# Prompt attention: the causal mask as a TensorE matmul, queries scaled and negated at eviction, the row maximum as one minimum

## What was changed

The constants for the mask change sign, and ScalarE copies the identity and the mask once into an fp32r tile. The query chunks are multiplied by -SC (the negated softmax scale) as ScalarE evicts them, so the scores in PSUM are already scaled and negated. TensorE adds the mask to the diagonal 128 columns of each group by a matmul of identity and mask that accumulates onto the scores. VectorE's mask addition, maximum and scaling become one minimum, which is the exponential's bias as it stands. The compressed branch and the sample's queries are adapted to the new sign and scale.

```diff
@@ constants
-    put("causal", np.where(p[None, :] > p[:, None], NEG, 0.0))
+    put("causal", np.where(p[None, :] > p[:, None], -NEG, 0.0))
...
-    put("cmpbias", np.where((i * 16 + 31 <= t) & (i < 31), 0.0, NEG))
+    put("cmpbias", np.where((i * 16 + 31 <= t) & (i < 31), 0.0, -NEG))
@@ tiles
+        maskr = work_r[:, :, :].rearrange("p c t -> p (c t)")[:, ybase + PAST:ybase + PAST + 2 * P]
@@ ScalarE
+            act.activation(maskr[:, 0:P], ident, ACT.Copy).then_inc(S("mask_set"), 1)
+            act.activation(maskr[:, P:2 * P], C("causal"), ACT.Copy).then_inc(S("mask_set"), 1)
...
-                    evict(g, halves(big[:, k, :]), accp[g % 4])
+                    evict(g, halves(big[:, k, :]), accp[g % 4], -SC if Q <= k < Q + 4 else 1.0)
...
-                    act.activation(pcm, pcm, ACT.Exp, scale=SC).then_inc(S("pc_exp"), 1)
+                    act.activation(pcm, pcm, ACT.Exp, scale=-1.0).then_inc(S("pc_exp"), 1)
...
-                                   bias=pst[:, u % 2, 1, g:g + 1], scale=SC,
+                                   bias=pst[:, u % 2, 1, g:g + 1], scale=-1.0,
@@ VectorE
-                        dve.tensor_copy(qbd[rows, :].rearrange("p (b g c t) -> p b g c t", g=2, c=4, t=4)[:, :, g, c, :],
-                                        sample(big[rows, Q + c, TP:T]))
+                        dve.tensor_scalar(qbd[rows, :].rearrange("p (b g c t) -> p b g c t", g=2, c=4, t=4)[:, :, g, c, :],
+                                          sample(big[rows, Q + c, TP:T]), -1.0 / SC, None, ALU.mult)
...
-            link(dve.tensor_reduce(pcs[:, 0, :], pc3, AXX, ALU.max))
+            link(dve.tensor_reduce(pcs[:, 0, :], pc3, AXX, ALU.min))
...
-                diag = ps[:, bank:bank + 2, qt * P:n]
-                link(dve.tensor_tensor(diag, diag, C("causal").unsqueeze(1).to_broadcast([P, 2, P]), ALU.add))
-                link(dve.tensor_reduce(pst[:, u % 2, 0, :], ps[:, bank:bank + 2, 0:n], AXX, ALU.max))
-                dve.tensor_scalar(pst[:, u % 2, 1, :], pst[:, u % 2, 0, :], -SC, None, ALU.mult).then_inc(S("pa_max"), 1)
+                dve.tensor_reduce(pst[:, u % 2, 1, :], ps[:, bank:bank + 2, 0:n], AXX, ALU.min).then_inc(S("pa_max"), 1)
@@ TensorE, p_scores
                 if u >= 2:
                     pe.wait_ge(S("pa_exp"), 2 * (u - 1))
+                else:
+                    pe.wait_ge(S("mask_set"), 2)
                 for g in range(2):
                     rows = slice(64 * g, 64 * g + 64)
-                    last = mm(ps[:, 2 * (u % 2) + g, 0:n], big[rows, Q + c, qt * P:qt * P + P],
-                              big[rows, (KSL, KWI)[br], 0:n], True, True)
+                    mm(ps[:, 2 * (u % 2) + g, 0:n], big[rows, Q + c, qt * P:qt * P + P],
+                       big[rows, (KSL, KWI)[br], 0:n], True, False)
+                for g in range(2):
+                    last = mm(ps[:, 2 * (u % 2) + g, qt * P:n], maskr[:, 0:P], maskr[:, P:2 * P], False, True)
                 last.then_inc(S("pa_sc"), 1)
```

More of the change, by code:

```diff
@@ L790, in evict_y, with evict @@
                     w_hi(last + 2)
-            def evict(g, out, src):
+            def evict(g, out, src, scale=1.0):
                 acc_done(act, g)
-                act.activation(out, src, ACT.Copy).then_inc(drained[g % 4], 1)
+                act.activation(out, src, ACT.Copy, scale=scale).then_inc(drained[g % 4], 1)
             act.wait_ge(S("xs_loaded"), 16)
```

## The computation

```python
def gqa_attend(q, k, v, mask):
    s = jnp.einsum('btgod,bsgd->bgots', qg, k).astype(jnp.float32) * (dh ** -0.5)
    s = jnp.where(mask, s, NEG_INF)
    p = jnp.where(mask, jax.nn.softmax(s, axis=-1), 0.0)
    o = jnp.einsum('bgots,bsgd->btgod', p.astype(v.dtype), v)
...
o_nsa = gate[..., 0:1] * o_cmp + gate[..., 1:2] * o_slc + gate[..., 2:3] * o_win
```

## Baseline

| what | value |
|---|---|
| time, median of 3 | 1891.04 us (1890.7 to 1891.56) |
| span of the profiled execution | 1886.2 us |
| PE busy over the span | 1784.0 us (95%) |
| DVE busy over the span | 933.4 us (49%) |
| ACT busy over the span | 689.7 us (37%) |
| 220 to 240 us, inside the stage: PE, DVE, ACT busy | 18.80, 18.35, 15.51 us of 20.00 |
| granted TensorE clock, 200 to 262 us | 1.00 |
| granted TensorE clock, 180 to 200 us | 0.74 |

### Profiler output for the unedited kernel

One profiled execution on the slowest core, in us unless ns is written; L12 is line 12 of the kernel. 1 busy time (PEld: TensorE's weight loads), 2 busy tenths in 40 slices (PEclk: granted clock), 3 DMA queues, 4 the chain that ended last, 5 costly groups with the idle time before them and its releaser, 6 DMA issues.

```text
span 1886.2 us, 32191 instructions
## 1 busy us (share of the span) xinstructions
PE 1784.0 (95%) x13639; PEld 1631.4 (86%) x13639; DVE 933.4 (49%) x1392; ACT 689.7 (37%) x1158; POOL 209.9 (11%) x198
## 2 busy tenths in 40 slices
PE   5998987899999999999999998899999999999996
PEld 4786555698977999999999998898969999999996
DVE  5894974447442644444312766646433644444223
ACT  2113754555234432222222428545244422222221
POOL 2451003221210000000000010113001000000000
PEclk9998999999999999999999999999999999999998
DMA  7897018745461122222222222536432222222221
GB/s 260 337 391 282 1 68 325 289 169 177 169 257 46 56 90 89 89 89 83 87 85 92 62 81 72 186 110 236 164 128 90 65 82 87 89 89 87 83 92 67
DMA packets 59656, 254.75 MB, mean 135 GB/s; under 512 B 10224, under 2 KB 10624, under 8 KB 45904
## 3 DMA queue, kind: packets, MB, share of 16 engines
q1 hardware_dynamic: 40320, 135.39, 21.9%
q0 software_dynamic: 14656, 109.53, 14.5%
q10 hardware_dynamic: 4576, 8.34, 1.2%
HBM read 244.89 MB, written 12.68 MB: 137 GB/s over the span
## 4 chain that ended last, share of the span: by engine, by line
PE 83%; DVE 9%; ACT 3%; DMA 3%; issue 1%; POOL 1%; SPq 0%; DVEq 0%; ACTq 0%; POOLq 0%
PE ps L1684 80%; PE ps L2018 2%; DMA mc<-in_cmpv,idx 1%; DVE small L1341 1%; DVE wring_r L1215 1%; ACT whi_r L723 1%; DVE work L1351 1%; DVE work L1170 1%; ACT work L923 1%; DMA big<-in_slck,idx 1%; DVE x L1175 1%; DVE mc L1645 1%; PE ps L1931 0%; DMA big<-in_mem 0%; DMA cst<-in_const 0%
## 5 line engine op out<-in xcount | busy, mean ns | idle before, releaser
L1684 PE MATMUL ps<-work_r,whi_r 128*128 128x272 f32 x4352 | 754.9, 290 | 17.7 <-DVE wring_r L1215 7.7
L1684 PEld LDWEIGHTS ps<-work_r,whi_r 128*128 128x128 f32 x4352 | 628.3, 189 | 28.8 <-issue 11.6
L723 ACT ACTIVATE whi_r<-wring 128x1024 fp32r<-128x1024 f32 (+1 forms) x232 | 242.4, 1045 | 783.6 <-PE ps L1684 782.4
L1684 PE MATMUL ps<-work_r,wring_r 128*128 128x272 f32 x2432 | 508.6, 290 | 0.0
L1215 DVE TENSOR_TENSOR wring_r<-wring,whi_r 128x1024 fp32r<-128x1024 f32 (+1 forms) x232 | 281.2, 1212 | 417.0 <-ACT whi_r L723 416.8
L1684 PEld LDWEIGHTS ps<-work_r,wring_r 128*128 128x128 f32 x2432 | 383.4, 190 | 0.0
L1684 PE MATMUL ps<-mc_r,whi_r 128*128 128x272 f32 x1216 | 246.4, 288 | 0.0
L598 POOL TENSOR_TENSOR sums<-sums 128x544 f32<-128x544 f32 (+1 forms) x60 | 83.9, 1399 | 1084.3 <-ACT sums L677 1082.8
L1684 PE MATMUL ps<-big_r,whi_r 128*128 128x272 f32 (+1 forms) x960 | 193.9, 287 | 0.0
L1684 PEld LDWEIGHTS ps<-mc_r,whi_r 128*128 128x128 f32 x1216 | 189.1, 188 | 0.2
L1684 PEld LDWEIGHTS ps<-big_r,whi_r 128*128 128x128 f32 x960 | 151.4, 189 | 0.6 <-DVE wring_r L1215 0.4
(11 more groups left out here) (314 smaller groups left out, 1983.6 us busy)
## 6 DMA issues: line engine op xcount, KB each, us to landing
wring<-w_ffn SPq DMA_DIRECT2D x88, 512.0 KB, 3.7
wring<-w_down SPq DMA_DIRECT2D x32, 512.0 KB, 3.6
mc<-in_memk POOLq DMA_DIRECT2D x12, 1024.0 KB, 9.3
wring<-w_w_out SPq DMA_DIRECT2D x16, 512.0 KB, 3.8
wring<-w_mk SPq DMA_DIRECT2D x16, 512.0 KB, 3.6
wring<-w_mv SPq DMA_DIRECT2D x16, 512.0 KB, 3.7
wring<-w_xq SPq DMA_DIRECT2D x16, 512.0 KB, 3.7
wring<-w_xo SPq DMA_DIRECT2D x16, 512.0 KB, 3.7
```

Source lines behind the costliest of these rows:

```text
L723: act.activation(dst, src, ACT.Copy).then_inc(S("w_hi"), 1)
L1684: return pe.matmul(out, lhsT, rhs, start=start, stop=stop, **kw)
```

## Forecast, written ahead of the run

TensorE was taken to bound the attention stage: 1.3 to 1.9 us added against 0.6 gained per block, 3 to 5 us over four, less about 1 at the ends, so 2 to 4 us lost. Forecast 1893.5 us, range 1887 to 1898.

## Timing with the edit

The edit cost 0.64% of the run time.

The changed kernel takes 1904.99 us at the median (1902.21 to 1907.95) against 1891.3 us (1890.7 to 1892.65) for the kernel before in the same comparison. The ratio is 1.0064, 95% interval [1.0050, 1.0078]: slower by 0.64%. That lies above the range of 1887 to 1898 us. The forecast was a loss of about 2.5 us, with the highest chance on a time within 0.2%. The loss came, and was some five times as large.

A forecast was written before the change was run, and what follows sets the result against it.

The forecast's parts named there:

- TensorE, not VectorE, paces the stage: Prompt's causal attention branches: TensorE segments run end to end, so the up to 19 us gain from VectorE alone was rejected.
- the obvious sum: Attention stage: mask addition and small scaling leave VectorE, 13.7 and 5.4 us over 32 units, a gain up to 19 us.
- faster VectorE work is worth about 0.6 us of a 19.4 us block: Per block of eight units: relief of VectorE buys about 0.6 us, including a TensorE wait worth about 0.26 us.
- the loop of transposes, eviction and values holds 3.07 us whatever VectorE does: Within a block, after 240.17 us in the trace before: this loop keeps its 3.07 us regardless of VectorE's speed.
- The cost of the two mask matmuls, put at 0.24 to 0.34 us per unit, with five and a half of eight units exposed to it: TensorE in each unit: 0.12 to 0.17 us per added matmul, so 1.3 to 1.9 us per block.
- Treating all four blocks as equal, at the full clock: Whole attention stage: a net loss of 0.7 to 1.3 us per block, taken over four blocks as 3 to 5 us.
- the ends of the stage give back about 1 us: Start and end of the attention stage: about 1 us regained, leaving 2 to 4 us lost.

## Afterwards

### Why the prediction failed: the mask matmuls and the clock of the first block

**The main cause.** The 64 mask matmuls make the kernel slower, by lengthening a TensorE sequence that had little slack; about half of the loss falls in the stage's first block, where the clock also stayed at its lower level for longer. The prediction was 1893.5 us; the changed kernel took 1904.99 against 1891.3. With the mask put back on VectorE and everything else of the change kept, the kernel took 1892.03 us against 1891.58 (ratio 0.9998, 0.9983 to 1.0014); with only the mask matmuls added to the kernel before, 1908.52 against 1891.58. With the mask matmuls in all blocks but the first it was 1898.53 against 1891.58, a loss of 7.0 us. Nothing else in the change has a cost that these times show; one of up to 0.14%, some 3 us, could hide in the interval.

A block is eight units, measured from one output eviction to the next, and the first from the first exponential to the first output eviction. A full-clock block takes 19.41 us before and 20.91 in the changed kernel, the first block 24.0 and 30.1.

**That TensorE, not VectorE, paces the stage: right.** The prediction turned down the obvious sum, 19.1 us of VectorE work removed, because TensorE's segments started end to end. The strongest check is the kernel with the mask left out on both engines: 1891.97 us against 1891.58, no gain, although 13.7 us of VectorE work were gone without replacement. In the changed kernel VectorE waited 27.7 us for scores, and TensorE was busy for 40.00 us of a window of 40.

**That faster VectorE work is worth about 0.6 us of a 19.4 us block: half of that.** It was 0.33 us (19.41 to 19.08), at the one place where TensorE waited for VectorE. All of it came with the mask addition still in place, when only the small scaling was gone. With the addition left out as well the block stayed at 19.08, so once the scaling was gone the addition held up nothing. That the loop of transposes, eviction and values holds 3.07 us whatever VectorE does was right: it is 3.07 us with no mask at all, and 3.08 in the changed kernel (253.20 to 256.28).

**The cost of the two mask matmuls, put at 0.24 to 0.34 us per unit, with five and a half of eight units exposed to it: the price too low, the exposure a little high, the product right.** The next segment starts 0.37 us later (249.41 to 249.78). Four of the eight units pay this in full. The other four fall where TensorE had a wait of about 0.2 to 0.3 us, and pay 0.19, 0.09, 0.07 and nothing. So of 2.96 us per block 1.83 shows (19.08 to 20.91), inside the 1.3 to 1.9 of the prediction, and 1.13 fills waits. That the two errors cancel is luck. Net of the 0.33 gained, a block costs 1.5 us, above the 0.7 to 1.3 of the prediction; what put it there is the gain, taken as 0.6.

The price itself was readable in the trace of before. The prediction divided a segment of eight transposes, less the latency of its first, by their number and got 0.12 each, its lower figure. A pair in a segment of its own took longer:

```profile
246.10 0.44 PE L1931 MATMUL ps<-cst,work 128*128 128x128 f32 x2
246.46 0.70 PE L1684 MATMUL ps<-big 64*128 64x256 f32 x4
```

From the start of the pair to the next segment it is 0.36 us. With four transposes it is 0.59 (232.40 to 232.99), with six 0.80, with eight 1.02: each further pair adds about 0.22, so some 0.15 of the 0.36 goes with the segment, whatever its length. This split is an estimate from those rows.

**Treating all four blocks as equal, at the full clock: this step failed.** This is the step that put the forecast outside its range. The prediction multiplied one full-clock block by four. The table of before showed a clock of 0.74 in 180 to 200 us, the first block, and the sum did not use it. The first block lost 6.0 us (24.0 to 30.1), four times the loss of a later one. In the changed kernel the clock stayed at its lower level until 16.1 us after the first exponential, before until 7.0 us. TensorE was busy in all of those extra 9.1 us at half rate, which by estimate costs about 4.5 us; the usual 1.5 us for the matmuls come on top: 6.0. Four blocks at 1.5 us would have given a loss of 6 us, about 1897 us, still inside the range of 1887 to 1898.

That the mask matmuls bring the longer low stretch is supported by eight kernels. The low stretch is the time at clock 0.50 around the entry of the stage, in one profile each. The three that issue mask matmuls in units 2 to 7 (the changed kernel, the mask matmuls alone, and the mask matmuls from the third unit on) had 20.5 us. The four without mask matmuls in the first block (before, mask on VectorE, no mask, mask matmuls from the ninth unit on) had 10.2 us. With them in the first two units only it was 13.6 us. The times follow: matmuls from the ninth unit on cost 0.35%, from the third on 0.57%, everywhere 0.64%.

Every execution also has its mean granted clock over the whole program. In the three kernels with mask matmuls in units 2 to 7 it was 0.981 or lower in 11 of 12 executions; in the four without any in the first block, in 6 of 68. So the difference is not that of one profile, although this mean doesn't tell in which stretch the clock was low. Why the clock came back later, in a stretch in which TensorE did more and waited less, is not settled; no run varied the matmuls' kind or their place within a unit. One reading warns against making too much of it: just ahead of the stage, where no mask matmul has run yet, the clock was low for 10.2 us in all five kernels with mask matmuls and for 6.8 in the three without. What those matmuls do on the array can't be the cause of that.

The Trainium skill, page "TensorE: Matmul & The Clock Gate", section "Part 1: The HAM clock gate", says that the array has a lower and a full level, and that sustained work releases the lower one. The two levels agree with the 0.50 and 1.00 here. The release does not agree simply: before, PE was busy without a gap from 184.8 us and the clock rose at 190.9; the changed kernel's PE is busy without a gap from 189.0 to 204.2 us, 15.2 us, and stays at 0.50 throughout. The same page notes that the length of the low stretch varies between runs of one kernel. The executions here agree for the program as a whole: the mean clock of the kernel before lay between 0.982 and 0.989 in 25 of them. That is the reason for calling the link supported rather than proved.

**That the ends of the stage give back about 1 us: wrong in sign.** The mask matmuls of the first two units stand ahead of the transposes that the first exponential waits for. From the first scores to those transposes it was 2.25 us instead of 1.46, so 0.8 us were lost there. The last block lost 1.2 us instead of 1.5, so the other end gave 0.3 back.

**The sum.** From the first exponential to the last output eviction the stage takes 91.9 us instead of 81.7: 6.0 in the first block, 1.5 in the second and the third, 1.2 in the fourth, together 10.3. With the 0.8 ahead of it, 11.1 us. The ratio gives 12.1 us (9.5 to 14.8), the medians 13.7. The remaining one to three us are not traced to a cause. The trace of the changed kernel is also longer outside the stage, 3.4 us more ahead of it and 4.5 behind it (last eviction to last residual addition 1620.9 against 1616.4 us). The clock can have a part in it: just ahead of the stage it was at 0.50 for 3.4 us longer (against that, of these two traces only that of before has 6.8 us at 0.50 near 20 us), and behind the stage, up to 1870 us, for 34.1 us against 23.9. By estimate these are worth half of themselves, 1.7 and 5.1 us, where TensorE sets the pace, and less elsewhere. With the mask back on VectorE the part behind the stage was 1621.7 us at an unchanged median, so it isn't the work of the mask matmuls; the profiled execution of the kernel before was a short one there.

### What to carry to other kernels

When two engines are both above 90% busy, look at the start times of the segments before moving work: where an engine's next segment starts as soon as the last one's length allows, it has no slack, and work moved there costs its full length, while the relieved engine only waits longer. Take the price of a short segment from the start of a segment as short to the start of the next, not from a long one divided by its count: 0.36 us for two, where the division gave 0.24. Price a stage separately for each granted clock; here the same added work cost 6.0 us in the block that TensorE entered at the lower clock after a wait, and 1.5 in a block at the full clock. A kernel with the disputed work left out altogether shows in one run what the relief can be worth at most.

### What the runs showed of the hardware that was not expected

Two accumulating fp32r matmuls of 128 x 128 on 128 columns delay the next segment by 0.37 us at the full clock and by 0.62 us at the lower one (196.25 to 196.87 us). That is 0.18 us each, as much as the 0.17 us of one with 272 columns in this kernel's long runs of them (4352 in 754.9 us): less than half the columns, and no cheaper. Part of it may be the price of a short segment, since two fp32 transposes on their own take 0.36 us and each further pair 0.22. No run issued more than two mask matmuls in a row, so the two parts are not told apart for fp32r.

The stay at the lower clock was 10.2 us in four kernels and twice that, 20.5 us, in three, with 13.6 us in one; and it lasted longest in those kernels in which TensorE had the most to do in the first block. In the changed kernel TensorE stayed at the lower level through 15.2 us of work without a gap in the records (189.0 to 204.2 us).

The time at the lower clock varies between executions of one kernel. The mean clock of the kernel before, 0.982 to 0.989 in 25 executions, stands for some 68 down to 42 us at 0.50, an estimate that takes all other time at 1.00; its profiled execution had 62.5 us.
